# A hybrid attention and convolution layer on eight cores: weights converted by DMAs, a place of its own for the second unit's x, attention products on GpSimd, new order tables

## The chip, the cores and the metric

The kernel runs on the 8 cores of one Trainium2 chip. Each core computes its own part of the batch, and nothing passes between cores. The metric is the device time of the slowest core, in microseconds. A core has TensorE (matmuls, into eight banks of PSUM), VectorE, ScalarE and GpSimd (called POOL in the profile), SyncE (SP) that issues DMAs, and 16 DMA engines. Instructions of one engine run in program order; engines wait for each other by semaphores.

## The reference

One layer over x (tokens by 1024), then a final RMSNorm:

```python
h = rms_norm(x, norm_g)
proj = h @ w_in                       # 2816 columns
q, k, v, g_attn, u_conv, g_conv = split(proj)
attn = windowed_gqa(q, k, v, sink)    # |t-s| <= 128, distance penalty, 8 heads, 2 kv heads
val, gate = split(u_conv)
conv = silu(layer_norm(depthwise31(val * sigmoid(gate)) + dw_b))
mix = concat([attn * silu(g_attn), conv * silu(g_conv)])
return rms_norm(x + mix @ w_out, final_g)
```

x_prompt is 8 x 4096 tokens and x_sample 2 x 16384. Each core takes one prompt sequence and a quarter of a sample sequence, 8192 tokens, with a halo of 128 tokens at either end of a segment.

## The kernel before

**Units and windows.** The tokens are handled in *windows* of 512 (16 of them, four query blocks of 128 each). The projections run over *units* of 512 tokens that lie 128 further on, 17 of them, unit 0 being a halo. For each unit x: `ldt` loads the transposed x (fp32, 2 MB) into the one tile XT; `sq` (ScalarE) squares it in four pieces, `ss` (TensorE) sums them, `rstd` (VectorE) makes the reciprocal root by integer shift and two Newton steps on a 128x128 tile (lines 658 to 671), `rb` (TensorE, line 380) spreads it over all partitions, `xn` (VectorE, L728, 8 instructions) writes the scaled bf16 XN. Then come eight-product chunks on TensorE: `k`, `v` (L414), `gl`/`gv` (the two halves of the GLU), `q`, `ga` (attention gate, L423), `gc` (convolution gate); k, gl, gv, q and gc have line 372. ScalarE takes them out of PSUM or makes the tanh of a gate (`ke ve gt qe gat gct`), VectorE finishes a gate (`gu` L757 into HB, `gad` into SGA and `gcd` into SGC, both L739).

For each window: scores `sc` (L442) in bank pair 6 and 7, exponential `ex` (L599), product with the distance table `mu` (VectorE, L762), `pv` (L453), division by the sum `pd` (VectorE, L768 to L773, into the fp32 tile TO), product with the attention gate `ma` (VectorE, L783), transpose `tr` (L462), copy `mt`. Beside it 16 small DMAs (stage `R`) copy HB four times shifted, `cv` (L473) is the convolution, `ya`, `yb` (ScalarE) and `yp` (GpSimd, L875) take it out, `sb` sums, `lnd` (VectorE) makes the layer norm's scale, `lnr` and `lnm` spread it, `td`, `ta`, `y` (VectorE, L825) apply it with the swish, and `z` (GpSimd, L883) multiplies by SGC. Last the output products `oa`, `ob` (L506) in banks 0 and 1, residual `od` (L832), norm `oq op of`, and store `st`; `xl` loads the residual's x into one of two buffers XTOK.

**What sets the order.** Five tables written out by hand, PE_ORDER, ACT_ORDER, DVE_ORDER, POOL_ORDER and SP_ORDER, each the program of one engine for one period, and the FIRST tables for the three periods ahead. `name@b` is a PSUM bank. In period p the window stages work on window p, the output on window p - 1, the projections on unit p + 2, the squares on unit p + 3; `+1` moves a stage to the next period's number, `-1` back. `walk` (L85) makes the lists, `bank_uses` (L118) the waits for free banks.

**Weights.** They lie in HBM as fp32, eleven megabytes w0 to w10 for w_in (w0: k and v; w1 to w4: one pair gl, gv each; w5, w6: q; w7, w8: ga; w9, w10: gc) and four, w11 to w14, for w_out. SP loads each into one of five places (R twice, PT, XTOK, T1; lines 244 to 254, 312 to 318) that are otherwise idle in the head; GpSimd casts it to bf16 (L859) or, for w_out, scales it by 0.5 or 0.25 as well (L862), and a place is loaded again when its cast is done. TensorE waits for casts at first use (L163 to L168, L391). ScalarE's first window stages wait for the last cast, since the places are needed (L589, L621).

The distance tables ET are made ahead of everything by ScalarE (25 activations, L524 to L538) and VectorE (L682 to L688).

## Time and profile before

| | |
|---|---|
| median of 3 runs | 1361.59 us (1361.27 to 1364.2) |
| the profiled execution, its own time | 1361.91 us |
| its span, first to last instruction | 1360.4 us |
| spans of the eight cores | 1354.0 to 1360.4 us |
| mean granted TensorE clock of the cores | 0.972 to 0.974 |
| HBM read, written, a core | 85.66 MB, 33.55 MB |

Times in the profile are microseconds from the start of the span of the slowest core. An engine's busy time counts its instructions, so two engines' times overlap. A wait is named by the instruction that ended it. Some matmul records are missing, so a group of eight may show as seven.

### The profile page before, as it was taken

The numbers are of one execution on the slowest core, as the hardware profiler recorded it, in microseconds if no ns is written. First come the engines' busy times: TensorE is split into PE (matmuls) and PEld (weight loads), VectorE is DVE, ScalarE is ACT, GpSimd is POOL, SyncE is SP. The second block draws the span as 40 slices with busy tenths as digits, with TensorE's granted clock in tenths as the row PEclk, the third lists the DMA queues.
The fourth block names the chain that finished last, engine by engine and source line by source line (L and its number), as shares of the span: only waits on it lengthen the run. The fifth ranks groups of instructions, "written<-read, shape, count | busy, mean of one in ns | idle before, by whom it ended". The sixth has DMA issues, their size and how long they took to land.

```text
span 1360.4 us, 28636 instructions; the slowest of 8 cores (1354.0 to 1360.4 us)
## 1 busy us (share of the span) xinstructions
PE 1194.4 (88%) x9599; PEld 594.8 (44%) x9744; DVE 892.8 (66%) x1773; ACT 700.6 (52%) x1029; POOL 231.1 (17%) x283
## 2 busy tenths in 40 slices
PE   1676899999999999999999999999999999999744
PEld 0332444444444544444444444444444445444321
DVE  6324577676858586776858586776768585866652
ACT  3213464555555464655556554745555555646431
POOL 5333011111211111111112111111112111111120
PEclk9888899999999999999999999999999999999968
DMA  8653233434241434434341424334342414324212
GB/s 259 226 158 93 79 82 125 128 125 128 75 134 47 170 82 143 109 125 129 103 133 59 151 61 155 98 130 123 125 129 90 126 49 162 81 94 98 84 41 93
DMA packets 77470, 156.47 MB, mean 115 GB/s; under 512 B 7440, under 2 KB 42512, under 8 KB 75408
## 3 DMA queue, kind: packets, MB, share of 16 engines
q1 hardware_dynamic: 77328, 154.63, 37.4%
q8 instruction: 82, 1.34, 0.4%
q14 instruction: 60, 0.49, 0.1%
HBM read 85.66 MB, written 33.55 MB: 88 GB/s over the span
## 4 chain that ended last, share of the span: by engine, by line
PE 72%; DVE 11%; issue 7%; ACT 7%; POOL 1%; DMA 1%; DVEq 0%; ACTq 0%; POOLq 0%; SPq 0%
PE ps L372 28%; PE ps L506 16%; PE ps L423 7%; PE ps L473 6%; PE ps L453 3%; PE ps L442 3%; PE ps L380 3%; PE ps L414 2%; ACT sb_TH L644 2%; DVE sb_XN L728 2%; ACT sb_T L646 2%; DVE sb_SGC L739 1%; DVE sb_T L813 1%; ACT sb_PT L599 1%; PE ps L401 1%
## 5 line engine op out<-in xcount | busy, mean ns | idle before, releaser
L372 PE MATMUL ps<-sb_XN,sb_Wp 128*128 128x512 bf16 x2165 | 514.5, 383 | 40.2 <-DVE sb_SGA L739 19.4
L372 PEld LDWEIGHTS ps<-sb_XN,sb_Wp 128*128 128x128 bf16 x2248 | 208.8, 98 | 280.7 <-issue 52.7
L599 ACT ACTIVATE sb_PT<-ps 128x1024 bf16<-128x1024 f32 x188 | 191.8, 1020 | 90.0 <-PE ps L442 85.7
L506 PE MATMUL ps<-sb_Wo,sb_MTA 128*128 128x512 bf16 x465 | 127.2, 387 | 45.7 <-DVE sb_SGC L739 24.9
L757 DVE SCALAR_TENSOR_TENSOR sb_HB<-sb_TH,ps 128x512 bf16<-128x512 f32 x68 | 46.6, 686 | 153.8 <-PE ps L372 149.9
L883 POOL TENSOR_TENSOR sb_MTC<-sb_T,sb_SGC 128x512 bf16<-128x512 f32 x64 | 74.2, 1159 | 402.1 <-DVE sb_T L825 402.1
L762 DVE TENSOR_TENSOR sb_PT<-sb_PT,sb_ET 128x1024 bf16<-128x1024 bf16 x192 | 130.9, 688 | 10.4 <-ACT sb_PT L599 10.2
L506 PE MATMUL ps<-sb_Wo,sb_MTC 128*128 128x512 bf16 x512 | 133.9, 385 | 0.0
L832 DVE TENSOR_TENSOR sb_XTOK<-ps,sb_XTOK 128x1024 f32<-128x1024 f32 x64 | 78.2, 1221 | 78.4 <-PE ps L506 73.6
L651 ACT ACTIVATE sb_TH<-sb_XTOK 128x1024 bf16<-128x1024 f32 x64 | 67.5, 1055 | 116.5 <-DVE sb_XTOK L832 116.5
L473 PE MATMUL ps<-sb_R,sb_DG 128*32 128x512 bf16 x2048 | 123.4, 383 | 1.5 <-DVE sb_XTOK L832 1.5
L423 PE MATMUL ps<-sb_Wp,sb_XN 128*128 128x512 bf16 x497 | 112.7, 379 | 1.0 <-issue 0.2
L838 DVE SCALAR_TENSOR_TENSOR sb_XTOK<-sb_XTOK,sb_SS,sb_fgb 128x1024 f32<-128x1024 f32 x64 | 82.1, 1283 | 36.3 <-POOL sb_SS L891 36.3
L888 POOL TENSOR_SCALAR sb_SS<-sb_SS 128x1 f32<-128x1 f32 x64 | 22.2, 347 | 482.6 <-ACT sb_TH L651 482.6
L728 DVE SCALAR_TENSOR_TENSOR sb_XN<-sb_XT,sb_ng,ps 128x512 bf16<-128x512 f32 x136 | 94.2, 737 | 7.7 <-PE ps L380 7.7
L506 PEld LDWEIGHTS ps<-sb_Wo,sb_MTA 128*128 128x128 bf16 x512 | 43.9, 99 | 101.9 <-issue 63.3
L555 ACT ACTIVATE sb_XSQ<-sb_XT 128x1024 bf16<-128x1024 f32 x68 | 71.4, 1059 | 31.4 <-DMA sb_XT<-xT 31.4
L442 PE MATMUL ps<-sb_QT,sb_KT 64*128 64x512 bf16 x384 | 75.8, 391 | 6.5 <-ACT sb_PT L599 6.5
L623 ACT ACTIVATE sb_T<-ps,sb_cvec 128x512 f32<-128x512 f32 x64 | 44.0, 687 | 72.4 <-PE ps L473 72.4
L644 ACT ACTIVATE sb_TH<-sb_T,sb_cvec 128x512 f32<-128x512 f32 x64 | 51.9, 811 | 56.3 <-DVE sb_T L819 53.2
L584 ACT ACTIVATE sb_TH<-ps 128x512 f32<-128x512 f32 x68 | 40.3, 593 | 78.4 <-PE ps L372 78.3
L453 PEld LDWEIGHTS ps<-sb_VP,sb_PT 128*128 128x128 bf16 x1536 | 62.3, 98 | 37.1 <-issue 18.8
(90 smaller groups left out, 1454.4 us busy)
## 6 DMA issues: line engine op xcount, KB each, us to landing
sb_R<-sb_HB SPq DMA_DIRECT2D x256, 135.0 KB, 3.1
sb_XT<-xT SPq DMA_DIRECT2D x16, 2048.0 KB, 9.8
sb_XTOK<-xtok SPq DMA_DIRECT2D x64, 512.0 KB, 3.6
y<-sb_XTOK SPq DMA_DIRECT2D x64, 512.0 KB, 3.1
sb_R<-w_in SPq DMA_DIRECT2D x4, 1024.0 KB, 15.2
sb_PT<-w_in SPq DMA_DIRECT2D x3, 1024.0 KB, 17.6
sb_XT<-xT SPq DMA_DIRECT2D x2, 1024.0 KB, 9.2
sb_XTOK<-w_in SPq DMA_DIRECT2D x2, 1024.0 KB, 20.1
```

The source lines that it names most:

```text
L372: m = t.matmul(P, lhsT=Wp[:, kc, c0:c0 + 128], rhs=XN[:, kc, x0:x0 + 512], start=(kc == 0), stop=(kc == KC - 1))
L423: m = t.matmul(P, lhsT=XN[:, kc, i * 128:(i + 1) * 128], rhs=Wp[:, kc, 1792:2304], start=(kc == 0), stop=(kc == KC - 1))
L442: m = t.matmul(PS[b + g], lhsT=KT[rows, kv_tile(x, i, kb), :], rhs=QT[rows, :, 128 * i:128 * i + 128], start=True, stop=True)
L453: m = t.matmul(P[:, a * 65:(a + 1) * 65], lhsT=PT[:, i % 2, kb, g, a * 128:(a + 1) * 128], rhs=VP[:, kv_tile(x, i, kb), g, :], start=(kb = ...
L473: m = t.matmul(P[32 * q:32 * q + 32, :], lhsT=DG[:, 4 * q + c, m8, :], rhs=R[:, q, c, 4 * m8:4 * m8 + 512], start=(m8 == 0), stop=(m8 == 7 ...
L506: m = t.matmul(PS[b + half], lhsT=MT[:, kc % 4, i * 128:(i + 1) * 128], rhs=Wo[:, kc, half * 512:half * 512 + 512], start=(kc == 0), stop= ...
L599: a.activation(out=PT[:, i % 2, kb, :, :], in_=PSA[:, b:b + 2, :], func=AF.Exp, scale=0.125, bias=kbias[:, kcol:kcol + 1] if edge else 0.0 ...
L644: a.activation(out=th, in_=T1[:, c, :], func=AF.Tanh, scale=cvec[:, 12 + c:13 + c], bias=cvec[:, 16 + c:17 + c])
L728: o = v.scalar_tensor_tensor(out=XN[:, kc, 128:640], in0=XT[:, kc, :], scalar=ng[:, kc:kc + 1], in1=P, op0=ALU.mult, op1=ALU.mult)
L762: v.tensor_tensor(out=PT[:, i % 2, kb, :, :], in0=PT[:, i % 2, kb, :, :], in1=ET[:, kb, :, :], op=ALU.mult).then_inc(s_pt, 1)
L832: v.tensor_tensor(out=XTOK[:, n % 2, :], in0=PSA[:, b:b + 2, :].rearrange("p a b -> p (a b)"), in1=XTOK[:, n % 2, :], op=ALU.add).then_inc ...
L838: v.scalar_tensor_tensor(out=XTOK[:, n % 2, :], in0=XTOK[:, n % 2, :], scalar=SS[:, sc:sc + 1], in1=fgb[:], op0=ALU.mult, op1=ALU.mult).th ...
```

## The change

1. **Weights by converting DMAs.** GpSimd no longer casts: it issues, for each weight, a DMA that reads fp32 and writes bf16 straight into Wp or Wo (for w_in, 8 runs of 256 elements in each of 128 partitions). w0 waits until x of unit 0 is in, w5 until x of unit 1, w11 until x of unit 2. The five places, the cast semaphore and the waits for the last cast go. The scalings of w_out move: 0.5 into the activation that copies v, 0.25 into the layer norm's scale and shift for the affine part.
2. **x of unit 1** goes to XR, which is R's memory, straight behind x of unit 0. The R copies of unit 1 wait until it is used up.
3. **The distance tables** are made by a stage `et`: on ScalarE behind the squares of unit 0, on VectorE behind xn of unit 0.
4. **`ma` moves** from VectorE to GpSimd, with waits for SGA and TO in both directions.
5. **All tables are new**, with other banks.

```diff
@@ PE_ORDER and others: replaced
+PE_ORDER = """
+    rb@4 cv0@3 sc02@6 cv1@2 sc10@6 oa0@0 sb0@3 ob0 sc11@6 v@4 sc12@6 oa1@0 pv00@5 ob1 k@4 pv01@5
+    gl0@2 sc20@6 pv10@5 gv0@0 tr0@5 sc21@6 gl1@1 gv1@4 sc22@6 oa2@0 pv11@5 ob2 sb1 gl2@2 gv2@4
+    sc30@6 tr1@5 oa3@0 sc31@6 ob3 gl3@2 gv3@4 cv2@0 sc32@6 pv20@5 cv3@1 pv21@5 sb2 ss0@4 q0@2 sb3
+    ss1 tr2@5 q1@0 ss2 pv30@5 ss3 q2@1 q3@2 lnm@0 lnr@3 ga0@1 pv31@5 ga1@2 ga2@4 tr3@5 gc0@1
+    sc00+1@6 ga3@2 gc1@4 gc2@1 sc01+1@6 gc3@0
+"""
+ACT_ORDER = """
+    gct3-1 ex01 ya0 ex02 yb0 ya1 ex10 yb1 ex11 oq0 ve ex12 ke oq1 gt0 ex20 sq0 sq1 mt0 ex21 gt1 ex22
+    oq2 gt2 ex30 mt1 ex31 oq3 gt3 ya2 ex32 yb2 ya3 yb3 sq2 qe0 sq3 mt2 qe1 qe2 qe3 gat0 ta0 gat1
+    gat2 mt3 ta1 gct0 ex00+1 ta2 gat3 gct1 ta3 gct2
+"""
+DVE_ORDER = """
+    y3-1 gcd2-1 xs gcd3-1 xn0 xn1 xn2 xn3 mu01 od0 mu02 mu10 mu11 of0 pd00 od1 mu12 pd01 pd10 of1
+    gu0 mu20 mu21 gu1 mu22 pd11 od2 gu2 of2 mu30 mu31 od3 gu3 of3 pd20 mu32 pd21 lnd rstd pd30 td0
+    pd31 gad0 y0 td1 gad1 gad2 td2 y1 gcd0 td3 y2 gad3 gcd1 mu00+1
+"""
+POOL_ORDER = """
+    z3-1 yp0 yp1 op0 ma00 ma01 op1 ma10 ma11 op2 op3 yp2 ma20 yp3 ma21 ma30 ma31 z0 z1 z2
+"""
+SP_ORDER = """
+    ldt st0 xl2 st1 xl3 st2 xl0+1 st3 R xl1+1
+"""
+PE_FIRST = (
+    "ss0@4 ss1 ss2 ss3",
+    "rb@3 k@0 v@1 gl0@2 gv0@5 gl1@6 gv1@7 ss0@4 ss1 ss2 ss3 gl2@0 gv2@1 gl3@2 gv3@5",
+    "rb@3 k@6 v@7 gl0@0 gv0@1 gl1@2 gv1@5 gl2@6 gv2@7 gl3@0 gv3@1 ss0@4 ss1 ss2 ss3 q0@2 q1@5 q2@6 q3@7 "
+    "ga0@0 ga1@1 ga2@2 ga3@5 gc0@0 gc1@1 gc2@2 gc3@3")
+ACT_FIRST = (
+    "sq0 sq1 sq2 sq3 et",
+    "sq0 sq1 sq2 sq3 ke ve gt0 gt1 gt2 gt3",
+    "ke ve sink gt0 sq0 gt1 sq1 gt2 sq2 gt3 sq3 qe0 qe1 qe2 qe3 gat0 gat1 gat2 gat3 gct0 gct1 gct2 gct3")
+DVE_FIRST = (
+    "rstd",
+    "xn0 xn1 xn2 xn3 xs+1 et gu0 gu1 rstd gu2 gu3",
+    "xn0 xn1 xn2 xn3 gu0 gu1 gu2 gu3 half rstd gad0 gad1 gad2 gad3 gcd0 gcd1 gcd2 gcd3")
+POOL_FIRST = (
+    "w0 w1 w2 w3 w4 w5 w6 w7 w8 w9 w10",
+    "w11 w12 w13 w14",
+    "")
+SP_FIRST = (
+    "ldt ldt+1 c",
+    "",
+    "ldt R")
...
+        XR = R[:, :, :, :].rearrange("p a b c -> p (a b c)").bitcast(F32)[:, 0:KC * 512].rearrange("p (k c) -> p k c", k=KC)
+        def x_of(u):
+            return XR if u == 1 else XT
...
-                        released(h, ("rb", x - 1, ()))
-                        h.dma_start(out=XT[:, :, :], in_=xT_d[seg, :, :, 512 * j + 256:512 * j + 768]).then_inc(s_xt, 16)
+                        if x >= 2:
+                            released(h, ("rb", 0 if x == 2 else x - 1, ()))
+                        h.dma_start(out=x_of(x)[:, :, :], in_=xT_d[seg, :, :, 512 * j + 256:512 * j + 768]).then_inc(s_xr if x == 1 else s_xt, 16)
...
-                if stage in first_use:
-                    t.wait_ge(s_cast, first_use[stage])
+                for n in first_use.get(stage, ()):
+                    t.wait_ge(s_w[n], 16)
...
-                                 in_=P.rearrange("p (a d) -> p a d", a=8), func=AF.Copy).then_inc(release(("v", x, ())), 1)
+                                 in_=P.rearrange("p (a d) -> p a d", a=8), func=AF.Copy, scale=0.5).then_inc(release(("v", x, ())), 1)
...
+                    v.wait_ge(s_half, 1)
+                    v.tensor_scalar(out=cvec[:, 4:12], in0=cvec[:, 4:12], scalar1=0.25, scalar2=None,
                                     op0=ALU.mult).then_inc(s_half, 1)
...
+                    if kind == "gad" and x >= 2:
+                        v.wait_ge(s_ma, 8 * (x - 2) + 2 * ix[0] + 2)
...
+                    if x or i:
+                        v.wait_ge(s_ma, 8 * x + 2 * i + g - 1)
                     v.tensor_tensor(out=TO[:, g, :].rearrange("p (a d) -> p a d", a=4), in0=Ov[:, :, 0:64],
...
-            for n in range(15):
-                at, before = place_of(n)
-                g.wait_ge(s_w[at], 16 * (before + 1))
-                if n < 11:
-                    g.tensor_copy(out=Wp[:, :, 256 * n:256 * n + 256],
-                                  in_=places[at].rearrange("p (k c) -> p k c", k=KC)).then_inc(s_cast, 1)
...
+                if kind == "w":
+                    if x == 0:
+                        g.wait_ge(s_xt, 32)
+                    elif x == 5:
+                        g.wait_ge(s_xr, 16)
+                    elif x == 11:
+                        g.wait_ge(s_xt, 48)
+                    if x < 11:
+                        g.dma_start(out=Wp[:, :, 256 * x:256 * x + 256],
+                                    in_=win_d[x, :, :].rearrange("p (k c) -> p k c", k=KC)).then_inc(s_w[x], 16)
+                    else:
+                        g.dma_start(out=Wo[:, 2 * (x - 11):2 * (x - 11) + 2, :],
+                                    in_=wout_d[x - 11, :, :].rearrange("p (k c) -> p k c", k=2)).then_inc(s_w[x], 16)
...
+                elif kind == "ma":
+                    i, h = ix
+                    if 4 * x + i >= 2 and h == 0:
+                        wz, iz = divmod(4 * x + i - 2, 4)
+                        filled(g, ("tr", wz, (iz,)))
+                    released(g, ("pv", x, ix))
+                    released(g, ("ga", x + 1, (i,)))
+                    g.tensor_tensor(out=MA[:, i % 2, 256 * h:256 * h + 256], in0=TO[:, h, :],
+                                    in1=SGA[:, i, 256 * h:256 * h + 256], op=ALU.mult).then_inc(s_ma, 1)
```

## Rows read from the trace of the kernel before

**Rows 1.** The page: busy time and share of each engine.
```profile
PE 1194.4 (88%) x9599; PEld 594.8 (44%) x9744; DVE 892.8 (66%) x1773; ACT 700.6 (52%) x1029; POOL 231.1 (17%) x283
```

**Rows 2.** Stretches: us, busy PE, PEld, DVE, ACT, POOL; clock; DMA share; GB/s.
```profile
75.10:126.90 51.80, 38.88 (x219) 18.07 (x225) 14.51 (x21) 13.43 (x21) 21.48 (x4) 0.96 0.55 165
126.90:209.30 82.40, 72.52 (x594) 35.39 (x604) 51.18 (x112) 44.99 (x62) 7.71 (x9) 0.90 0.23 67
...
511.15:586.50 75.35, 71.98 (x593) 35.95 (x602) 53.25 (x109) 42.79 (x62) 11.30 (x16) 1.00 0.39 114
...
1264.10:1360.40 96.30, 50.36 (x370) 24.92 (x373) 46.79 (x83) 29.10 (x42) 14.39 (x23) 0.78 0.22 77
```

**Rows 3.** Waits: engine, line, releaser: total us, times, longest.
```profile
PE ps L506 <- DVE sb_SGC L739: 24.9, 15, 1.9
...
PE ps L372 <- DVE sb_SGA L739: 19.4, 19, 5.0
```

**Rows 4.** Timeline of the head: start, us, engine, line, instruction.
```profile
16.45 3.88 ACT L555 ACTIVATE sb_XSQ<-sb_XT 128x1024 bf16<-128x1024 f32 x4
...
21.23 1.89 POOL L859 CAST sb_Wp<-sb_R 128x2048 bf16<-128x2048 f32 x1 [1.13 <-DMA sb_R<-w_in]
21.40 1.80 DVE L658 TENSOR_SCALAR sb_NWT<-sb_VR 128x128 int32<-128x128 int32 x1
...
24.56 1.98 DVE L670 SCALAR_TENSOR_TENSOR sb_RSC<-sb_NWA,sb_RSC 128x128 f32<-128x128 f32 x1 [0.23 <-DVE sb_NWA L667]
...
27.43 1.79 DVE L670 SCALAR_TENSOR_TENSOR sb_RSC<-sb_NWA,sb_RSC 128x128 f32<-128x128 f32 x1
...
37.15 3.57 PE L372 MATMUL ps<-sb_XN,sb_Wp 128*128 128x512 bf16 x8 [5.73 <-DVE sb_XN L728]
```

**Rows 5.** DMAs of the first 30 us: packets and rate; issues, KB, us to landing.
```profile
DMA packets 3803, 7.69 MB, mean 256 GB/s; under 512 B 822, under 2 KB 3126, under 8 KB 3162
...
sb_XT<-xT SPq DMA_DIRECT2D x2, 1024.0 KB, 9.2
```

**Rows 6.** Groups by form, 511.15 to 586.53: busy us, mean ns, idle before.
```profile
L883 POOL TENSOR_TENSOR sb_MTC<-sb_T,sb_SGC 128x512 bf16<-128x512 f32 x4 | 4.6, 1160 | 25.5 <-DVE sb_T L825 25.5
...
L783 DVE TENSOR_TENSOR sb_MA<-sb_TO,sb_SGA 128x256 bf16<-128x256 f32 x8 | 3.4, 421 | 0.3
...
L670 DVE SCALAR_TENSOR_TENSOR sb_RSC<-sb_NWA,sb_RSC 128x128 f32<-128x128 f32 x2 | 0.6, 293 | 0.2
...
L658 DVE TENSOR_SCALAR sb_NWT<-sb_VR 128x128 int32<-128x128 int32 x2 | 0.5, 226 | 0.2
```

**Rows 7.** Timeline: from unit 0's last sum to unit 1's first product.
```profile
59.66 0.29 DVE L707 TENSOR_SCALAR sb_VR<-ps 128x128 f32<-128x128 f32 x1 [2.51 <-PE ps L401]
...
69.56 5.36 DVE L728 SCALAR_TENSOR_TENSOR sb_XN<-sb_XT,sb_ng,ps 128x512 bf16<-128x512 f32 x8 [1.75 <-PE ps L380]
...
75.54 3.00 PE L372 MATMUL ps<-sb_XN,sb_Wp 128*128 128x512 bf16 x7 [6.11 <-DVE sb_XN L728]
```

**Rows 8.** Timeline of PE: spreads of the root in three periods, and products.
```profile
134.80 2.07 PE L380 MATMUL ps<-sb_RSC,sb_SEL 128*128 128x128 f32 x8
...
202.53 1.05 PE L380 MATMUL ps<-sb_RSC,sb_SEL 128*128 128x128 f32 x8
...
576.27 3.61 PE L372 MATMUL ps<-sb_XN,sb_Wp 128*128 128x512 bf16 x16 [0.92 <-DVE sb_SGA L739]
579.72 1.05 PE L380 MATMUL ps<-sb_RSC,sb_SEL 128*128 128x128 f32 x8
```

**Rows 9.** Timeline: scaling of w_out on POOL and VectorE beside it.
```profile
118.35 5.36 POOL L862 TENSOR_SCALAR sb_Wo<-sb_XTOK 128x2048 bf16<-128x2048 f32 x1
...
118.56 5.23 DVE L661 TENSOR_SCALAR sb_RSC<-sb_NWT 128x128 int32<-128x128 int32 x1
```

**Rows 10.** Timeline of VectorE: the copy of XN in the head and in a period.
```profile
67.39 0.42 DVE L719 COPY sb_XN<-sb_XN 128x1024 bf16<-128x1024 bf16 x1
...
579.99 0.97 DVE L719 COPY sb_XN<-sb_XN 128x1024 bf16<-128x1024 bf16 x1
```

More of the change, by code:

```diff
@@ L260, in build_nc @@
         s_const = {n: sem("c_" + n) for n in ("ng", "dww", "cvec", "kb", "id", "id32", "sink", "fg")}
-        s_w, s_cast = [sem("w%d" % i) for i in range(5)], sem("wcast")
+        s_w = [sem("w%d" % i) for i in range(15)]
         s_memset, s_iota, s_dg = sem("memset"), sem("iota"), sem("dg")
@@ L554, in scalar_program @@
                         a.wait_ge(s_ssq, 3 * x + p - 1 if p else 3 * x)
-                    a.activation(out=XSQ[:, p % 2, :, :], in_=XT[:, 2 * p:2 * p + 2, :], func=AF.Square).then_inc(s_xsq, 1)
+                    a.activation(out=XSQ[:, p % 2, :, :], in_=x_of(x)[:, 2 * p:2 * p + 2, :], func=AF.Square).then_inc(s_xsq, 1)
                 elif kind == "ke":
```

137 lines of the change are left out of this document (47 added, 90 removed).

## The prediction

> **What bounds the kernel now.** I read the engine shares first, then the stretches, then the waits, then the timeline at both ends. TensorE is busy 88% of the span, VectorE 66%, ScalarE 52%, GpSimd 17% [rows 1]. By stretches [rows 2] the time is three things. (a) A head: no projection runs before 37.15 [rows 4], unit 0 takes 38 us, unit 1 nearly 52, and the stretch of the first attention window (126.9 to 209.3) is still loose, with a granted clock of 0.90. (b) Fourteen almost equal periods of 75.4 us with TensorE busy 72.0; the clock is 1.00 there. (c) A tail of 96 us, half of it idle, a chain of latencies. In the periods two waits of TensorE stand out [rows 3]: before the first output product for the last gate tile (SGC), 24.9/15 = 1.66 us each, and before the last gate projections for the last SGA tile; without the one 5.0 us wait of the head that is 14.4/18 = 0.80 us each. Together 2.46 us a period: VectorE gets through too late a cluster of layer norm, gates, y, and attention products. So the periods can fall to about 75.4 - 2.46 = 72.9 us and not below; their matmuls aren't touched.
>
> **Head, unit 0.** The squares begin at 16.45, after 25 exponentials [rows 4]. They now go first, but x lands only when it did (its halves took 9.2 us in the median, one behind the other [rows 5]), and the first activation has the table load ahead of it. I take 0.3 us. The reciprocal root behind them has three operations of 1.80, 1.98 and 1.79 us [rows 4]; the same forms take 0.23 and 0.29 in a quiet stretch [rows 6]. Each of the three began while a GpSimd cast of a weight was running. The casts are gone: 4.8 us less. The first projection comes at 37.15 - 5.1 = 32.0. If making the transfers' descriptors on GpSimd blocks VectorE as a cast does, this 4.8 is 0; I take all, and keep the 0 for the range. The Trainium skill (SBUF — State Buffer, Who interferes with whom) says that VectorE and GpSimd share a port pair held by one of them for a whole instruction, and that descriptors made on GpSimd starve under some VectorE operations; by it part of the 4.8 us could come back as later weights.
>
> **Head, unit 1.** Before, its squares, reciprocal root and scaling followed unit 0's last projection: reciprocal root from 59.66, scaling at 69.56, first product at 75.1 [rows 7]. Now its x has its own place, so squares (ScalarE) and root (VectorE) run beside unit 0's gl/gv products. The mask tables move behind unit 0's scaling on both engines, 8 x 0.6 = 5 us, which VectorE does while TensorE multiplies. From 32.0: k at the lower clock level, 1.2 GHz, 8 x 0.43 = 3.5 (seven took 3.00 [rows 7]), v 1.9, eight chunks of 1.73 (sixteen products in 579.72 - 576.27 = 3.45 [rows 8]) 13.8; the four sums of squares 0.9; and some 2.2 us of waiting, since the third square waits for the first sum and the evacuation of k stands behind the fourth square on ScalarE, with all banks in use. That is 54.3. Then spreading the root 1.1, scaling 5.36 [rows 7], handoffs 0.25: first product of unit 1 at 61.0 where it was 75.1, 14.1 us earlier in all.
>
> **Head, unit 1 to the first window.** Before, 75.1 to 134.80 (the root of unit 2 spread [rows 8]) was 59.7 us. In it VectorE stood 5.2 us in one small operation beside a 5.36 us GpSimd scaling of w_out [rows 9], and TensorE waited 5.0 us for it [rows 3]; the four sums of unit 2 stood between q and ga, each with a wait. Now: k 3.5, v 1.9, eight chunks 13.8, sums with two waits 3.4, q, ga, gc 12 x 1.73 = 20.8, two score pairs with an exponential between them 2.0: 45.4. So that spread comes at 106.4, 28.4 us earlier.
>
> **Are the weights there?** The trace has no transfer issued by GpSimd and none that converts. Lower bound: such a megabyte moves like the loads of the first 30 us, 256 GB/s [rows 5], 4.1 us. Upper bound: GpSimd makes it ready at the pace of its slowest instruction over 2048 elements a partition, 5.4 us [rows 9], or conversion halves the rate, 8.2 us. Issue begins when x of unit 0 is in, about 15; the x of unit 1 shares the engines, so add 8 us. At 4.1 us the fifth weight is in at 15 + 8 + 20.5 = 43.5, and its product is due at 47 to 49; the eleventh at 68, due at 99. At 8.2 they are in at 64 and 113: the fifth is 15 us late, and the eleventh, due by then at 114, is not: +15 us. I take the lower one, being nearest in kind (same engines, same bytes), so +0. The Trainium skill (DMA: Bandwidth & Descriptors, Anatomy of one DMA) fits such a transfer as 2.0 us plus bytes over 436e3 per us, 4.4 us a megabyte; by it nothing is late either. What queues behind a slow weight: GpSimd's own later work (yp, ma) and, through w11's wait for the third x, w_out; that is due only at the first output product, after 165.
>
> **First window.** From one spread to the next it took 202.53 - 134.80 = 67.7 us [rows 8]. It has no output products (8 x 1.73 = 13.8 us less than a period), so at full clock 72.9 - 13.8 = 59; before, the granted clock was 0.90 [rows 2], part of it at 1.2 GHz. With little idle time ahead of it now I take 61.5: 6.2 us earlier. Head in all: 28.4 + 6.2 = 34.6.
>
> **Periods.** Eight products of 421 ns leave VectorE [rows 6], 3.4 us of 53. They go to GpSimd; there a 512-wide product of the same types takes 1160 ns [rows 6], so a 256-wide one some 0.6, 4.8 us a period, with GpSimd at 11.3 us busy before [rows 2]. Each adds 0.2 us to the path pd, ma, tr, and may wait behind a cast or z (1.16). I walked the new order from the last sum of y on (PE durations as above): tr of block 3 is due 14.1 us after it and its product is ready at 12.4; gate banks are needed 1.2 to 2.1 us after they are free; z3 is ready at 26.6, needed at 29.0; the scaled x ready at 30.7, needed at 33.1. Each wait ends at least 1.2 us before its use, so the two waits go: 14 x 2.46 = 34.4. Against it: a VectorE operation with two SBUF inputs or a copy that meets a GpSimd one is held until that ends (the XN copy took 0.97 us under a z, 0.42 in the head [rows 10]). Eight new GpSimd products meet such an operation perhaps every second time, 8 x 0.5 x 0.4 = 1.6 us of VectorE a period, mostly within the slack; I charge 0.2 a period, 2.8. On SP's queue the R copies still follow the last gv and cv3, and have the whole gate stretch, over 20 us, before cv0. The Trainium skill (GPSIMD Engine Reference, Engine selection) would keep two-input products on VectorE since GpSimd is about twice as slow; the rows (some 600 against 421 ns) agree in direction, and by that rule alone the move loses 1.4 us a period, 20 in all, and the time would be 1316. Here VectorE's time at that place is what TensorE waits for, and GpSimd's isn't.
>
> **Tail.** Same layer norm, gate, output chain and the same two buffers for the residual. I take 0, with 3 us either way. The new scalings (v by 0.5, one 8-wide product) cost nothing: they ride on existing operations or run once beside products.
>
> **Sum.** The profiled execution is 1361.9 us (span 1360.4 and 1.5 around it), 0.3 above the median 1361.6. 1361.9 - 34.6 - 34.4 + 2.8 = 1295.7; as a median 1296. About 0.2% (2.7 us) is what a measurement of this kernel can tell from no change.
>
> **Rivals.**
> 1. The periods don't get shorter: GpSimd's products, held by and holding VectorE, put a wait for MA (before tr) or still for SGC in the place of the old ones. For it: 1.2 us of slack is two such meetings, and the table has to hold for all engines at once. Against: VectorE loses 3.4 us of work in just that stretch. Time 1296 + 32 = 1328; half of it 1312. Chance 0.18. The rule of the GPSIMD page above is a case of it, with its 1316.
> 2. The weights come late in the head, or the root of unit 0 is still held: +5 to +15, 1301 to 1311. For it: no row shows such a transfer. Chance 0.13.
> 3. Better than that: no meetings, a shorter tail, first window at 59: 1296 - 2.8 - 3 - 2.5 = 1288, down to 1284. Chance 0.08.
> 4. Slower than before: descriptors for 1024 pieces of a weight are made so slowly that the weight stream is the head. With P us a weight, the eleventh is in at 15 + 11P and due at 99; it loses all 66 us from P = 13.7 on. At P = 20 it is 136 us late: 1296 + 136 = 1432. Against: no GpSimd instruction of the head takes over 5.4 us. Chance 0.03.
> 5. Weights are fetched but the early projection isn't reached because the unit stays bound by x (head gains only 10): 1320. Chance 0.05.
>
> **Numbers.** My forecast has 0.53. The range takes in rivals 1, 2, 3 and 5: 1284 to 1329. Faster 0.95, same 0.01, slower 0.04 (rival 4 and what I don't see).
>
> **What would show it.** First projection at 32, unit 1 at 61, first spread for unit 2 at 106; no casts on GpSimd, and L658 at 0.2 us in the head; weights landing by 45 (fifth) and 70 (eleventh). In the periods 72.9 to 73.2 us, no wait of TensorE for SGC or SGA, VectorE at some 50 us. It is wrong if the period stays above 74.5, if TensorE waits for MA or for a weight, or if the tail grows past 99 us.

## The result, and the profile after

The changed kernel takes 1298.38 us (median of 4 runs, 1296.61 to 1300.04), the kernel before in the same comparison 1361.98 us (4 runs, 1361.27 to 1364.2): ratio 0.953, 95% interval 0.9512 to 0.9549. The forecast was 1296, its range 1284 to 1329. The total is close; of the reasons behind it several are not what the runs show, and misses of both signs partly cancelled. The profiled execution took 1300.04 us, its slowest core (6) has a span of 1298.5 us.

The page of the changed kernel, its shares of busy time and three groups of it (answers to [rows 1, 5, 6]):

```profile
PE 1210.3 (93%) x9744; PEld 586.2 (45%) x9744; DVE 840.6 (65%) x1646; ACT 693.5 (53%) x1029; POOL 290.5 (22%) x411
...
L892 POOL TENSOR_TENSOR sb_MA<-sb_TO,sb_SGA 128x256 bf16<-128x256 f32 x128 | 103.5, 808 | 406.0 <-DVE sb_TO L777 402.9
...
sb_Wp<-w_in POOLq DMA_DIRECT2D x11, 512.0 KB, 32.5
...
sb_Wo<-w_out POOLq DMA_DIRECT2D x4, 512.0 KB, 29.2
```

TensorE is busy 93% of the span where it was 88%, GpSimd has the new products, and a weight now needs some 30 us from issue to landing, with up to eleven in flight at once (eleven are issued by 28.2 us on core 6, the four of w_out from 51.8 on). The KB of these rows count what arrives.

**Where the time went.** The yardstick is the start of the spread of the root over the partitions (the first of eight matmuls that read RSC: L369, or L380 before), once a unit. It cuts each core's span at the same places. The table has the profiled execution of each kernel, means over its eight cores: the spread of units 0, 1 and 2; the first window (spread of unit 2 to that of unit 3; in brackets the longest of a core); the 13 periods from there to the last spread, divided by 13; the tail behind the last spread; the longest span. The run's median stands first; it and every mean leave out executions in which one die ran over 1% longer than the other at a lower granted clock (one each of e1, e2, e5, e6, e11 and e12).

| kernel | median us | unit 0 | unit 1 | unit 2 | first window | period | tail | longest |
|---|---|---|---|---|---|---|---|---|
| before | 1362.0 | 27.4 | 64.5 | 130.9 | 67.9 (68.3) | 75.43 | 177.8 | 1360.4 |
| changed | 1298.4 | 24.7 | 56.5 | 109.3 | 63.0 (68.1) | 73.10 | 168.6 | 1298.5 |
| e1 products back on VectorE | 1297.4 | 24.6 | 56.9 | 109.4 | 62.7 (65.7) | 73.11 | 169.0 | 1293.9 |
| e2 before + products on GpSimd | 1368.0 | 27.5 | 64.9 | 132.2 | 67.1 (68.2) | 75.61 | 178.8 | 1365.9 |
| e3 old order of SP | 1301.4 | 24.6 | 55.6 | 109.0 | 62.6 (65.6) | 73.10 | 173.8 | 1298.6 |
| e4 exponentials first | 1296.1 | 24.6 | 57.3 | 109.8 | 62.3 (65.8) | 73.10 | 167.9 | 1294.6 |
| e5 squares behind ex22 | 1292.2 | 24.3 | 54.7 | 107.7 | 61.7 (61.7) | 73.10 | 168.2 | 1289.8 |
| e6 x of unit 1 in XT | 1297.8 | 25.6 | 60.1 | 113.8 | 62.2 (63.4) | 73.10 | 169.0 | 1298.6 |
| e7 = e4 + e5 | 1294.3 | 24.5 | 55.3 | 108.7 | 61.7 (61.8) | 73.10 | 168.6 | 1294.5 |
| e8 weights ungated | 1292.9 | 24.6 | 55.8 | 108.7 | 63.0 (65.5) | 73.10 | 167.8 | 1292.4 |
| e9 before + new period tables | 1316.7 | 27.2 | 63.7 | 128.8 | 62.7 (63.9) | 73.08 | 169.1 | 1315.0 |
| e10 old head tables | 1309.1 | 24.2 | 61.2 | 121.7 | 62.6 (65.6) | 73.10 | 168.7 | 1306.5 |
| e11 = e5 + e8 | 1291.2 | 24.3 | 55.2 | 108.1 | 61.8 (61.9) | 73.10 | 168.0 | 1289.9 |
| e12 oa0 early | 1295.6 | 24.1 | 55.4 | 108.3 | 63.2 (65.3) | 73.07 | 169.3 | 1294.0 |

From before to changed, in the mean of the cores: head 21.6, first window 4.9, periods 13 x 2.335 = 30.4, tail 9.2 (of which the fourteenth period 2.3), together 66.0. The slowest core gains 61.9 only, mainly because core 6 has a first window of 68.1 us while six of the eight have 61.7. Within one kernel the head and the first window differ between cores by several us and the period by hundredths, so the mean of the cores reads effects that the slowest core hides. It has a scatter of its own: five kernels with the same head tables and gates (changed, e1, e3, e5, e12) spread unit 2 at 107.7 to 109.4, so a difference of under 2 us there is not read as an effect. The period can be read to hundredths.

**The head.** Timeline of core 0 of the changed kernel, the core from which the forecast's rows were read, VectorE and then TensorE (start, length, instruction):

```profile
21.18 0.23 DVE L646 TENSOR_SCALAR sb_NWT<-sb_VR 128x128 int32<-128x128 int32 x1
...
22.64 0.29 DVE L658 SCALAR_TENSOR_TENSOR sb_RSC<-sb_NWA,sb_RSC 128x128 f32<-128x128 f32 x1
...
23.83 0.29 DVE L658 SCALAR_TENSOR_TENSOR sb_RSC<-sb_NWA,sb_RSC 128x128 f32<-128x128 f32 x1
```

```profile
32.04 3.57 PE L361 MATMUL ps<-sb_XN,sb_Wp 128*128 128x512 bf16 x8 [5.73 <-DVE sb_XN L725]
35.41 2.97 PE L403 MATMUL ps<-sb_Wp,sb_XN 128*128 128x128 bf16 x32
...
46.82 0.29 PE L390 MATMUL ps<-sb_XSQ,sb_onesb 128*32 128x128 bf16 x8 [1.20 <-ACT sb_XSQ L547]
47.77 0.40 PE L390 MATMUL ps<-sb_XSQ,sb_onesb 128*32 128x128 bf16 x8 [0.65 <-ACT sb_XSQ L547]
48.25 8.51 PE L361 MATMUL ps<-sb_XN,sb_Wp 128*128 128x512 bf16 x32
56.59 1.05 PE L369 MATMUL ps<-sb_RSC,sb_SEL 128*128 128x128 f32 x8
63.37 3.15 PE L361 MATMUL ps<-sb_XN,sb_Wp 128*128 128x512 bf16 x7 [5.72 <-DVE sb_XN L725]
```

The three operations that took 1.80, 1.98 and 1.79 us [rows 4] now take 0.23, 0.29 and 0.29, the price that the quiet rows had given [rows 6]. The first projection is at 32.04, where the forecast had 32.0, and the first product of unit 1 at 63.37, where it had 61.0: 5.1 and 11.7 us ahead of before. On core 6, the slowest, both come 1.5 us later (33.57 and 64.85), since its x lands at 16.45 and not at 14.93.

**The periods.** Two views of core 0 over the same stretch of some ten periods (9.5 before, 9.85 changed), first TensorE's waits of the kernel before, then the windows (us; busy time of PE, PEld, DVE, ACT, POOL; clock; DMA share; GB/s) of before and of the changed kernel:

```profile
PE ps L506 <- DVE sb_SGC L739: 16.6, 10, 1.9
PE ps L372 <- DVE sb_SGA L739: 9.6, 12, 1.0
```

```profile
400.00:1120.00 720.00, 685.98 (x5601) 342.48 (x5680) 513.05 (x1043) 411.81 (x596) 108.55 (x151) 1.00 0.38 112
```

```profile
400.00:1120.00 720.00, 720.00 (x5901) 349.23 (x5900) 500.80 (x984) 415.86 (x609) 165.72 (x237) 1.00 0.40 120
```

TensorE waited 26 of 720 us for gate tiles before (the 34 us that its busy time leaves are too many, since some 80 matmul records are missing: 5601 beside 5680 weight loads). Now it is busy for all 720, at full clock, and the view of its waits is empty there. 73.1 us is its own work; the other new tables tried (e9, e12) have 73.08 and 73.07.

### The profile page after: what moved, and what is told of

Same layout as the page of the kernel before. It is cut to its first block, busy times and chain, and to the rows that moved or that the text cites. A ratio compares the mean times of both kernels' runs of the same rounds, so it can differ in the third digit from the quotient of the medians.

```text
span 1298.5 us, 29074 instructions; the slowest of 8 cores (1286.5 to 1298.5 us)
## 1 busy us (share of the span) xinstructions
PE 1210.3 (93%) x9744; PEld 586.2 (45%) x9744; DVE 840.6 (65%) x1646; ACT 693.5 (53%) x1029; POOL 290.5 (22%) x411
## 4 chain that ended last, share of the span: by engine, by line
PE 90%; DVE 3%; DMA 3%; ACT 2%; issue 2%; POOL 0%; SPq 0%; DVEq 0%; POOLq 0%; ACTq 0%
PE ps L361 38%; PE ps L495 17%; PE ps L412 9%; PE ps L462 9%; PE ps L431 5%; PE ps L442 4%; PE ps L369 4%; PE ps L403 2%; DMA sb_XT<-xT 2%; PE ps L451 1%; DVE sb_XN L725 1%; PE ps L474 1%; PE ps L390 1%; DVE sb_XTOK L827 1%; ACT sb_XSQ L547 1%
## 5 line engine op out<-in xcount | busy, mean ns | idle before, releaser
L361 PE MATMUL ps<-sb_XN,sb_Wp 128*128 128x512 bf16 x2248 | 523.5, 383 | 11.6 <-DVE sb_XN L725 11.5
L892 POOL TENSOR_TENSOR sb_MA<-sb_TO,sb_SGA 128x256 bf16<-128x256 f32 x128 | 103.5, 808 | 406.0 <-DVE sb_TO L777 402.9
L495 PE MATMUL ps<-sb_Wo,sb_MTA 128*128 128x512 bf16 x512 | 135.4, 388 | 16.0 <-POOL sb_MTC L883 9.2
L412 PE MATMUL ps<-sb_Wp,sb_XN 128*128 128x512 bf16 x512 | 118.2, 379 | 0.0
L833 DVE SCALAR_TENSOR_TENSOR sb_XTOK<-sb_XTOK,sb_SS,sb_fgb 128x1024 f32<-128x1024 f32 x64 | 81.9, 1280 | 28.5 <-POOL sb_SS L901 28.4
L883 POOL TENSOR_TENSOR sb_MTC<-sb_T,sb_SGC 128x512 bf16<-128x512 f32 x64 | 74.1, 1157 | 109.6 <-DVE sb_T L820 109.6
L725 DVE SCALAR_TENSOR_TENSOR sb_XN<-sb_XT,sb_ng,ps 128x512 bf16<-128x512 f32 x128 | 85.6, 740 | 2.9 <-PE ps L369 2.9
L875 POOL CAST sb_YY<-sb_T 128x512 bf16<-128x512 f32 x64 | 39.6, 619 | 192.4 <-ACT sb_T L611 192.4
L495 PEld LDWEIGHTS ps<-sb_Wo,sb_MTC 128*128 128x128 bf16 x512 | 50.8, 99 | 62.6 <-issue 3.8
L442 PEld LDWEIGHTS ps<-sb_VP,sb_PT 128*128 128x128 bf16 x1536 | 59.5, 98 | 35.0 <-issue 19.1
L462 PEld LDWEIGHTS ps<-sb_R,sb_DG 128*32 128x32 bf16 x2048 | 48.9, 96 | 56.9 <-issue 12.6
L564 ACT ACTIVATE sb_QT<-ps 128x512 bf16<-128x512 f32 x64 | 38.2, 597 | 67.2 <-PE ps L361 67.2
```

The costliest lines, as they stand in the source:

```text
L361: m = t.matmul(P, lhsT=Wp[:, kc, c0:c0 + 128], rhs=XN[:, kc, x0:x0 + 512], start=(kc == 0), stop=(kc == KC - 1))
L412: m = t.matmul(P, lhsT=XN[:, kc, i * 128:(i + 1) * 128], rhs=Wp[:, kc, 1792:2304], start=(kc == 0), stop=(kc == KC - 1))
L442: m = t.matmul(P[:, a * 65:(a + 1) * 65], lhsT=PT[:, i % 2, kb, g, a * 128:(a + 1) * 128], rhs=VP[:, kv_tile(x, i, kb), g, :], start=(kb = ...
L462: m = t.matmul(P[32 * q:32 * q + 32, :], lhsT=DG[:, 4 * q + c, m8, :], rhs=R[:, q, c, 4 * m8:4 * m8 + 512], start=(m8 == 0), stop=(m8 == 7 ...
L495: m = t.matmul(PS[b + half], lhsT=MT[:, kc % 4, i * 128:(i + 1) * 128], rhs=Wo[:, kc, half * 512:half * 512 + 512], start=(kc == 0), stop= ...
L725: o = v.scalar_tensor_tensor(out=XN[:, kc, 128:640], in0=x_of(x)[:, kc, :], scalar=ng[:, kc:kc + 1], in1=P, op0=ALU.mult, op1=ALU.mult)
```

## The experiments

### What shortened the periods: the move, or the tables?

The forecast said: VectorE is too late with the gates, eight products leave it, so the waits go. e1 takes that move back and keeps the rest of the change; e2 makes it alone; e9 keeps the whole kernel before, head, casts and all, and changes the periods' tables alone.

e1:
```
 DVE_ORDER: ... pd00 ma00 od1 mu12 pd01 ma01 pd10 ma10 ... pd11 ma11 ... pd20 ma20 mu32 pd21 ma21 ... pd30 ma30 td0 pd31 ma31 gad0
-POOL_ORDER: z3-1 yp0 yp1 op0 ma00 ma01 op1 ma10 ma11 op2 op3 yp2 ma20 yp3 ma21 ma30 ma31 z0 z1 z2
+POOL_ORDER: z3-1 yp0 yp1 op0 op1 op2 op3 yp2 yp3 z0 z1 z2
-                    g.tensor_tensor(out=MA[...], in0=TO[...], in1=SGA[...], op=ALU.mult)
+                    v.tensor_tensor(out=MA[...], in0=TO[...], in1=SGA[...], op=ALU.mult)
```

> The changed kernel with the attention-and-gate products back on VectorE, each behind its pd; the new tables otherwise kept. Question: do the shorter periods (73.07 us where the kernel before had 75.4) come from the move to GpSimd or from the new order? Theory A (the move is needed): VectorE gets 8 x 0.42 = 3.4 us of work back in each period, the slack of 1.2 to 2.4 us in my walk is used up, waits for SGC or SGA or MA come back, the period is 74.5 to 75.5 and the time 1298 + 14 x 1.4 to 2.4 = 1318 to 1332. Theory B (the order of the tables is what counts): the period stays at 73.0 to 73.4 and the time at 1297 to 1303; GpSimd no longer touches VectorE's operations. The head stays as it is in both.

Measured: 1297.4 us, ratio 0.9522 (0.9506 to 0.9538), the changed kernel's 0.953 within its interval; period 73.11, and TensorE waits for nothing in those ten periods. Theory A falls.

e2:
```
-DVE_ORDER of before: ... pd00 mu11 ma00 mu12 of1 pd01 gu0 ma01 ...
+DVE_ORDER: the same without the eight ma
-POOL_ORDER: z2-1 z3-1 yp0 op0 op1 op2 yp1 op3 yp2 yp3 z0 z1
+POOL_ORDER: z2-1 z3-1 yp0 op0 ma00 op1 ma01 ma10 ma11 op2 yp1 op3 yp2 ma20 yp3 ma21 ma30 z0 ma31 z1
```

> The kernel before with only the attention-and-gate products moved to GpSimd, the old tables and the old head kept. If taking 3.4 us a period off VectorE is enough by itself (theory A), the waits for SGC and SGA shrink by 1 to 2 us a period and the time is 1333 to 1348. If the order is what counts (theory B), the old order gives little: products on GpSimd stand behind the output additions and casts there, tr waits for MA instead, and the time is 1355 to 1370. Head and the root of unit 0 (three operations of 1.8 us) as before in both.

Measured: 1368.0 us, ratio 1.004 (1.0026 to 1.0054): slower by some 6 us, where theory A wanted a gain; the periods are 0.18 us longer, not shorter. The time is B's, though the reason that I had written for B is not seen: TensorE's waits over the same ten periods are nearly the old ones:

```profile
PE ps L506 <- DVE sb_SGC L742: 14.0, 10, 1.5
PE ps L372 <- DVE sb_SGA L742: 9.5, 10, 1.3
```

e9:
```
-PE_ORDER, ACT_ORDER, DVE_ORDER, POOL_ORDER, SP_ORDER of before
+PE_ORDER, ACT_ORDER, SP_ORDER of the changed kernel; DVE_ORDER and POOL_ORDER of e1
```

> The kernel before, with its head, weights, casts and places for x as they were, but with the changed tables of the periods (PE, ACT, DVE, SP; the attention-and-gate products stay on VectorE). What the tables are worth alone. Theory (the tables carry the periods and the shorter tail, the head's work carries the head): spread of unit 2 at 128 to 134 as before, periods 73.1, tail 167 to 170: 1362 - 14 x 2.37 - 8 = 1318 to 1325. Rival: GpSimd's later casts or the old head hold the first window as well, and the time is 1325 to 1335.

Measured: 1316.69 us, ratio 0.9669 (0.9652 to 0.9686). Periods 73.08, tail 169.1 and the spread of unit 2 at 128.8 are the first theory's, and the first window is 62.7, so the old head and casts don't hold it. So the tables of the periods, with nothing else of the change, give some 45 of the 63.6 us.

Why the move by itself gives nothing is seen on VectorE at the turn of a period. Timeline of the kernel before, core 0, TensorE and then VectorE:

```profile
504.34 1.05 PE L380 MATMUL ps<-sb_RSC,sb_SEL 128*128 128x128 f32 x8
...
509.16 0.81 PE L506 MATMUL ps<-sb_Wo,sb_MTA 128*128 128x512 bf16 x3 [1.60 <-DVE sb_SGC L739]
```

```profile
504.61 0.97 DVE L719 COPY sb_XN<-sb_XN 128x1024 bf16<-128x1024 bf16 x1
505.50 0.68 DVE L825 SCALAR_TENSOR_TENSOR sb_T<-sb_TH,sb_T 128x512 f32<-128x512 f32 x1
506.10 0.67 DVE L739 SCALAR_TENSOR_TENSOR sb_SGC<-sb_TH,ps 128x512 bf16<-128x512 f32 x1
506.70 1.39 DVE L728 SCALAR_TENSOR_TENSOR sb_XN<-sb_XT,sb_ng,ps 128x512 bf16<-128x512 f32 x2
508.02 0.68 DVE L739 SCALAR_TENSOR_TENSOR sb_SGC<-sb_TH,ps 128x512 bf16<-128x512 f32 x1
```

and of the changed kernel, again TensorE and then VectorE:

```profile
540.50 1.05 PE L369 MATMUL ps<-sb_RSC,sb_SEL 128*128 128x128 f32 x8
...
545.85 1.02 PE L495 MATMUL ps<-sb_Wo,sb_MTA 128*128 128x512 bf16 x4
```

```profile
540.77 0.61 DVE L715 COPY sb_XN<-sb_XN 128x1024 bf16<-128x1024 bf16 x1 [0.43 <-PE ps L361]
541.47 0.69 DVE L739 SCALAR_TENSOR_TENSOR sb_SGC<-sb_TH,ps 128x512 bf16<-128x512 f32 x1
542.07 5.35 DVE L725 SCALAR_TENSOR_TENSOR sb_XN<-sb_XT,sb_ng,ps 128x512 bf16<-128x512 f32 x8
```

The first output product is written into the PSUM bank in which the last gate's result lies (bank 2 before, bank 0 now), so it waits until VectorE has made the gate tile from it. Before, this last gate tile stood on VectorE behind the copy, a y, another gate tile and the first scaling of x, and was ready 508.70 - 504.34 = 4.4 us after the spread. The first output product was due 1.60 us ahead of 509.16, 3.2 us after the spread. Now the y and the other gate tile are done before the copy and the scaling is behind: the tile is ready 1.7 us after the spread and the product comes 5.3 us after it. None of the eight moved products stands in that stretch. The other wait has a like cause. VectorE's own waits over the ten periods, the kernel before and then e2:

```profile
DVE sb_SGA L739 <- ACT sb_TH L576: 18.8, 10, 1.9
```

```profile
DVE sb_SGA L742 <- ACT sb_TH L576: 18.3, 10, 1.9
```

VectorE stood 1.9 us a period in its fixed order before a gate tile whose tanh ScalarE had not made, with y and layer norm work queued behind, and taking products off it doesn't change that. In the changed kernel this wait isn't among VectorE's waits of the stretch. The banks differ there too: before, gc2 took bank 3 straight from the last attention gate ga3, while in the new table ga3 lies in bank 2, which is next used by a convolution of the following period.

### Which table? The output product's place in TensorE's

```
-PE_ORDER: rb@4 cv0@3 sc02@6 cv1@2 sc10@6 oa0@0 sb0@3 ...
+PE_ORDER: rb@4 cv0@3 sc02@6 oa0@0 cv1@2 sc10@6 sb0@3 ...
```

> The changed kernel with the first output product of a period moved forward in TensorE's table, by a convolution and a score pair (2.7 us), to about the place that it had before. Theory: the wait for the last gate tile (SGC, 1.66 us a period before) went because TensorE was given other work ahead of that product, not because VectorE has less to do; so 0.5 to 2 us of it come back, the period is 73.6 to 75 and the time 1305 to 1325. Rival: VectorE's new order (both gate tiles ahead of the scaling of x) has that tile ready in time anyway: period 73.1 to 73.3, time 1297 to 1301.

Measured: 1295.6 us, ratio 0.9513 (0.9496 to 0.953), period 73.07. My theory fell; the rival's period holds (its time, 1297 to 1301, was a little high). The timeline of e12, core 0, TensorE and then VectorE:

```profile
535.22 1.05 PE L369 MATMUL ps<-sb_RSC,sb_SEL 128*128 128x128 f32 x8
...
538.37 1.04 PE L495 MATMUL ps<-sb_Wo,sb_MTA 128*128 128x512 bf16 x4
```

```profile
536.18 0.69 DVE L739 SCALAR_TENSOR_TENSOR sb_SGC<-sb_TH,ps 128x512 bf16<-128x512 f32 x1
```

The product is due 3.15 us after the spread, as before, and the tile is ready after 1.65. Its bank is the same as in the changed kernel. So the place of this product in TensorE's table wasn't needed; the 2.7 us by which VectorE's order brings the tile forward (4.4 less 1.65) are more than the 1.66 of the wait. VectorE's old order inside the new tables was not run. For SGA no edit was run at all, so how far it is ScalarE's order (when the tanh comes), VectorE's (what stands behind it) or the change of bank stays open.

### The head: own place, order of the sums, exponentials, gates of the weights

e10, the order of unit 0's and unit 1's squares and sums as before, with the banks of before, all else of the change kept:
```
-PE_FIRST: ... gv1@7 ss0@4 ss1 ss2 ss3 gl2@0 ... | ... gv3@1 ss0@4 ss1 ss2 ss3 q0@2 ...
+PE_FIRST: ... gl3@2 gv3@0 ss0@4 ss1 ss2 ss3 | ... q0@0 q1@1 ss0@4 q2@2 q3@3 ss1 ga0@0 ga1@1 ss2 ...
 (ACT_FIRST and DVE_FIRST of before to match, with the exponentials where the change has them)
```

> The changed kernel with the head tables of before for TensorE, ScalarE and VectorE (sums of squares behind all products of unit 0, and between q and ga of unit 1; fewer banks); weights by DMA, no casts and the own place of x of unit 1 stay. What the places of the squares and sums in the head are worth. Theory (the order gives a good part of the head's gain, as my forecast had it for unit 1): the first product of unit 1 comes 6 to 10 us later than in the changed kernel (64.9), and the spread of unit 2 at 118 to 126: time 1308 to 1316. Rival (the casts were what held the head): the spread of unit 2 is at 110 to 114 and the time 1298 to 1303.

Measured: 1309.1 us, ratio 0.9616 (0.96 to 0.9631). Unit 2 is spread at 121.7, 12.4 us later than in the changed kernel: more than half of the head's 21.6. Order and banks went back together, so this is the worth of both. The first product of unit 1 is 6.2 us later on core 0 (69.56) and 3.2 on core 6, where 6 to 10 was expected; the rest comes in unit 1. The chain of waits of its core 6 passes through a square four times in unit 1 (at 91.98, 97.63, 105.06 and 110.69), where TensorE goes on only when ScalarE has made it (start, length, what):

```profile
91.98 1.06 ACT sb_XSQ L547
...
110.69 1.06 ACT sb_XSQ L547
```

e6, the x of unit 1 in the one place again, behind unit 0's scaling:
```
-            return XR if u == 1 else XT
+            return XT
-    "ldt ldt+1 c",  "",
+    "ldt c",  "ldt",
```

> The changed kernel with the x of unit 1 loaded into the one place of x again, behind the scaling of unit 0 (which ends at 33.3). Theory: the load takes 8 to 14 us beside the weight transfers, so the squares of unit 1 start at 42 to 47 instead of 38, the root comes 5 to 10 us later and with it the first product of unit 1 (64.9 in the changed kernel); the spread of unit 2 is 5 to 10 us later, the time 1303 to 1308. Rival: unit 0's products end only at 58 anyway, so the load is hidden: time 1297 to 1301.

Measured: 1297.8 us, ratio 0.9533 (0.9519 to 0.9547), the rival's time; but unit 1 is spread 3.6 and unit 2 4.5 us later in the mean of the cores, a little less than the theory wanted. The longest first window was 63.4 there, not 68.1, and that hid it. By the slowest core the second place for x is worth nothing in these runs, by the mean of the cores about 4.5 us in the profiled executions and 2.1 us over all executions (mean span 1293.7 against 1291.6).

e4, exponentials and mask tables ahead of unit 0's squares again:
```
-    "sq0 sq1 sq2 sq3 et",                    "rstd", "xn0 xn1 xn2 xn3 xs+1 et gu0 ...
+    "et sq0 sq1 sq2 sq3",                    "et rstd", "xn0 xn1 xn2 xn3 xs+1 gu0 ...
```

> The changed kernel with the distance exponentials and mask products first again on ScalarE and VectorE, ahead of the squares and the root of unit 0. In the head ScalarE waits for x until 16.45 to 17, and then still for a table load of 1.28 us. Theory: the exponentials fit under that wait (before, 25 of them ended at 16.4), so nothing of unit 0 is later, the table load hides, and ScalarE's later stretch (34 to 38 us, where it stood 11.4 us behind VectorE) is free: first projection 33.5 to 32.3, spread of unit 2 1.5 to 4 us earlier, time 1294.5 to 1297. Rival: the exponentials' masks meet GpSimd's building of the diagonal tables, the squares come later by 2 to 4 us and the time is 1299 to 1302.

Measured: 1296.08 us, ratio 0.951 (0.9494 to 0.9526). ScalarE on core 0, first the changed kernel, then e4:

```profile
14.93 1.28 ACT L547 ACT_TABLE_LOAD   x1 [14.93 <-DMA sb_XT<-xT]
16.22 3.90 ACT L547 ACTIVATE sb_XSQ<-sb_XT 128x1024 bf16<-128x1024 f32 x4
```

```profile
8.73 1.28 ACT L517 ACT_TABLE_LOAD   x1 [8.73 <-DVE sb_MTA L665]
...
16.60 3.88 ACT L547 ACTIVATE sb_XSQ<-sb_XT 128x1024 bf16<-128x1024 f32 x4
```

The exponentials end just when the changed kernel starts its squares, so that part of the change gains nothing: the spread of unit 0 is at 24.7 and 24.6, unit 2 at 109.3 and 109.8. The time lies in the theory's range, but the earlier spread that was to bring it did not come, so this is luck; the rival's later squares did not come either. The slowest core's first window is shorter (65.8 and 68.1), and this edit does nothing there that I can show.

e8, the three waits of GpSimd ahead of the weight transfers taken out:
```
-                    if x == 0:
-                        g.wait_ge(s_xt, 32)
-                    elif x == 5:
-                        g.wait_ge(s_xr, 16)
-                    elif x == 11:
-                        g.wait_ge(s_xt, 48)
```

> The changed kernel with the weight transfers issued at once, without waiting for x. What the order of the transfers is worth: the weights now share the DMA engines with the x of unit 0. Theory: x of unit 0 and with it the first projection is later by a good part of one weight stream, 5 to 12 us, and the weights are in earlier, which nobody needs (TensorE waited for none): time 1302 to 1310. Rival: x is ahead in the queues anyway, or the early weights help unit 0: 1296 to 1299. It also shows how fast a transfer issued by GpSimd is with nothing ahead of it.

Measured: 1292.91 us, ratio 0.9493 (0.9481 to 0.9505). Both of my cases missed: x of unit 0 is not late (spread at 24.6, with the waits at 24.7), and the time is 5.5 us below the changed kernel. The issue comes only 5 us earlier, since GpSimd builds other tables until 12 us (core 6):

```profile
12.07 9.82 POOL L855 DMA_DIRECT2D sb_Wp<-w_in  x11
```

The first half of x is in by then, and the fifth weight lands no earlier (52.7 against 52.1 on core 6). Unit 2 comes 0.6 us earlier in the mean, which is within the scatter, and the longest first window is 65.5 rather than 68.1. The waits protect nothing that these runs show. Why the slowest core gains that much was not settled.

### The first window, and the tail

e5:
```
-ACT_ORDER: ... gt0 ex20 sq0 sq1 mt0 ex21 gt1 ex22 oq2 ...
+ACT_ORDER: ... gt0 ex20 mt0 ex21 gt1 ex22 sq0 sq1 oq2 ...
```

> The changed kernel with the first two squares of the next x moved on ScalarE from between ex20 and mt0 to behind ex22. Theory: in the first window these squares wait for the x of unit 3 (4.9 us on core 6), the exponentials of block 2 and mt0 stand behind them, and that makes the first window 68.1 us on core 6 and 65.3 on core 0, where core 1 (x there in time) has 61.7. With the edit it is 61 to 63 on all cores, the periods stay at 73.07 and the slowest core comes in 3.5 to 6.5 us earlier: 1292 to 1295. Rival: the fallen clock of that stretch, or something else of the first window, sets its length and the wait only hides it: window 66 to 68, time 1297 to 1300. A third way: in the periods the squares are now late for the four sums before q, and the period grows by 0.2 to 0.6 us, time 1300 to 1307.

Measured: 1292.2 us, ratio 0.9487 (0.9475 to 0.95). The first window is 61.7 on all eight cores, the period unchanged. e7 and e11, which keep the edit, have 61.7 to 61.9 on all cores; every kernel without it has a core at 63.4 or more. Core 6 of the changed kernel, ScalarE and TensorE, and the window from 130 to 140:

```profile
125.67 1.02 ACT L589 ACTIVATE sb_PT<-ps 128x1024 bf16<-128x1024 f32 x1
131.59 2.00 ACT L547 ACTIVATE sb_XSQ<-sb_XT 128x1024 bf16<-128x1024 f32 x2 [4.91 <-DMA sb_XT<-xT]
133.50 0.58 ACT L601 ACTIVATE sb_MTA<-ps 128x512 bf16<-128x512 bf16 x1
133.98 1.01 ACT L589 ACTIVATE sb_PT<-ps 128x1024 bf16<-128x1024 f32 x1
```

```profile
135.13 0.61 PE L431 MATMUL ps<-sb_QT,sb_KT 64*128 64x512 bf16 x2 [3.43 <-ACT sb_PT L589]
```

```profile
130.00:140.00 10.00, 6.57 (x34) 2.70 (x33) 2.65 (x6) 4.91 (x6) 0.67 (x1) 0.73 0.03 9
```

and core 1, whose x came in time:

```profile
124.24 2.00 ACT L547 ACTIVATE sb_XSQ<-sb_XT 128x1024 bf16<-128x1024 f32 x2 [0.53 <-DMA sb_XT<-xT]
```

```profile
130.00:140.00 10.00, 9.06 (x64) 3.87 (x66) 4.13 (x8) 3.90 (x6) 0.67 (x1) 1.00 0.01 2
```

A square whose result nobody needs for 20 us waits for a transfer in ScalarE's order, and exponentials that TensorE needs now stand behind it. TensorE idles, its granted clock falls to 0.73 (part of the time at 1.2 instead of 2.4 GHz), and 6.4 us are gone. Which cores are hit changes from run to run. The shortest that this window gets is 61.7 us. Of the median's gain of 6.2 us not all need be this: unit 2 is spread 1.6 us earlier in e5's profile, within the scatter of the head.

e3:
```
-    ldt st0 xl2 st1 xl3 st2 xl0+1 st3 R xl1+1
+    ldt st0 st1 xl2 xl3 st2 xl0+1 st3 R xl1+1
```

> The changed kernel with the old order of SP's queue in the periods (st0 st1 xl2 xl3 instead of st0 xl2 st1 xl3). Theory: the 6 us that the tail lost come from this, because in the last window the load of the tokens of block 2 no longer stands behind the store of block 1, and od2 waited 6.7 us for it before and 1.5 after. Then the tail goes back to about 173 to 175 us, the periods stay at 73.07, and the time is 1302 to 1305. Rival: the tail is shorter because the work before od2 is (order of VectorE, GpSimd's share); then od2 waits longer but the time is 1297 to 1300.

Measured: 1301.35 us, ratio 0.955 (0.9536 to 0.9565); tail 173.8 where it was 168.6, periods as they were; the time is just under the 1302 to 1305 of the theory. VectorE's wait for the tokens in the last window, on core 0 of the changed kernel and then of e3 (before, it was 4.8):

```profile
DVE sb_XTOK L827 <- DMA sb_XTOK<-xtok: 1.8, 1, 1.8
```

```profile
DVE sb_XTOK L827 <- DMA sb_XTOK<-xtok: 5.2, 1, 5.2
```

So 5.1 of the tail's 9.2 us come from one swap on SP's queue: the load of the last window's third block no longer stands behind the store of the second. The wait itself is 3.4 us of them. With the period's 2.3 that leaves 1.7 us of the tail unexplained.

### Edits together

e7 and e11:
```
e7:  the edits of e4 and of e5
e11: the edits of e5 and of e8
```

> The two edits before together: the distance exponentials first, and the squares behind ex22. If both theories hold their gains add, since one lies ahead of the spread of unit 2 and the other behind it: 1288 to 1293. If the head's gain moves the x of unit 3 no earlier (it is loaded behind unit 2's scaling), the first window keeps what the edit of the squares gives and no more. Rival: only one of the two counts, and the time is that of the better one.

> The changed kernel with the squares behind ex22 and the weight transfers issued at once. Both edits alone gave 1292.3 and 1292.9 against 1298.4. Theory: both act on the first window of the slowest core (the late x of unit 3), so they overlap: 61.7 on all cores, and the time is 1290 to 1293. Rival: the weights issued at once also start the head earlier, and the gains add: 1286 to 1289.

Measured: e7 1294.25 us (ratio 0.9501, 0.9488 to 0.9513), above the 1288 to 1293 of its theory and no better than e5 alone, as the unchanged head of e4 would have it. e11 1291.2 us (0.9486, 0.9471 to 0.9501): the gains of e5 and e8 overlap. e5 and e11 can't be told apart, and either beats the changed kernel by 6 to 7 us.

## Why the prediction came close, and where its steps failed

**Periods: right size, wrong cause.** I took 14 x 2.46 less 2.8, 31.6 us; measured are 2.33 a period, 32.7 for 14. But the step "eight products leave VectorE, so the two waits go" failed: the tables without the products (e1, e9) give all of it, the products without the tables (e2) lose 6 us. I had counted VectorE's work in the stretch where the order of four operations, and a wait for ScalarE, set the time. VectorE was busy 53 of 75 us [rows 2]; at such a share a late tile is first a question of order. Rival 1, that the periods stay, was false for the same reason: it too hung on the products.

**The charge.** GpSimd's product takes 0.81 us in the mean and 0.67 in the median (I estimated 0.6). The 1.6 us of VectorE a period behind the charge are mis-sized: over 720 us VectorE is busy 528.42 us in e1 and 500.80 in the changed kernel, 27.6 us or 2.8 a period less, where eight products of 421 ns are 3.4. Part of that gap is only in the records, since a product and its successor overlap by some 0.08 us. The other operations' lengths summed over ten periods of core 0 are 54.1 us a period in e1 and 54.5 in the changed kernel: they got 0.4 us longer. The row of e1:

```profile
400.00:1120.00 720.00, 720.00 (x5901) 349.29 (x5900) 528.42 (x1065) 416.96 (x610) 100.40 (x157) 1.00 0.39 120
```

None of it reaches TensorE, so the 2.8 us charged in the sum were 0. The Trainium skill (GPSIMD Engine Reference, Engine selection) puts such products at about twice VectorE's time on GpSimd. Here it is 0.81 against 0.42 us, and the trace agrees; the 1316 us that I had drawn from the rule alone did not come, as TensorE waits for neither. The Trainium skill's advice to leave the products where they were would have cost nothing. TensorE waits for MA in the last window alone (two waits, 4.5 us on core 0; before, with the products on VectorE, 4.7).

**Unit 0.** The 4.8 us for the root are confirmed, and the descriptors made on GpSimd didn't bring a slow operation back in that place. On core 0 the squares start at 16.22, 0.23 us earlier (0.3 forecast), and the first projection at 32.04 (32.0). This step is right on the core that it was read from, and what moves it on core 6 is its later x. The 0.23 us in front of the squares don't show in the mean of the cores when the exponentials go first again (e4).

**Unit 1 and unit 2.** 14.1 us earlier at unit 1's first product was the forecast, 11.7 is measured on core 0. The 2.4 us between are v with 2.97 us for 1.9 (1.1) and the last 32 products with 8.51 us where 6.91 is their length at full clock (1.6; the granted clock of core 0 was 0.91 from 40 to 60); TensorE's waits for squares, 1.85 us, are a little under the 2.2 foreseen. The next leg took 109.49 - 63.37 = 46.1 us, with 45.4 forecast. The order of the sums with its banks is the greater part of the head's gain (12.4, e10), the place of x a smaller one (4.5, e6); the two may overlap, so they don't add up with the casts' share, of which the 2.7 us at unit 0's spread are the part that is seen by itself; casts alone were not taken back in a run.

**Weights.** Here a term that the sum had at 0 failed. The fifth weight landed at 51.7 on core 0 and at 52.1 on core 6, where the forecast had 43.5, and the eleventh at 74.1, where it had 68. On five of the eight cores (1, 2, 3, 5 and 7) TensorE waited for a weight in unit 0, by 0.3 to 2.2 us; in e1 core 0 waited 3.0. That is what the prediction had named as a sign of being wrong, and rival 2 in a small form. TensorE's waits of core 7 and its timeline on core 1:

```profile
PE ps L361 <- DMA sb_Wp<-w_in: 2.2, 1, 2.2
```

```profile
52.23 3.61 PE L361 MATMUL ps<-sb_XN,sb_Wp 128*128 128x512 bf16 x16 [1.17 <-DMA sb_Wp<-w_in]
```

The forecast counted x of unit 1 among the loads beside the weights, but not x of unit 2, which on core 0 was issued at 31.9 and landed at 49.8: the third and fourth weight landed 10.6 us apart (36.4 and 47.0), those from the fifth on 3.5 us in the mean. No run held that load back, so this cause is argued from the times. It cost so little because the products were late too: the first product of the fifth weight was due at 53.1 on core 0 and at some 51 on cores 1, 3 and 5, not at 47 to 49. Their pace, DMA view of core 6 over the first 110 us (tenths busy in 40 slices of 2.75 us):

```profile
DMA  1279999999999999999999999999996058893000
```

The engines are busy without a gap to about 83 us. The Trainium skill (DMA: Bandwidth & Descriptors, Anatomy of one DMA) gives a fit from which I had estimated 4.4 us a megabyte for one transfer. The trace has none by itself; in the stream one landed every 3.5 us. Rival 4, slow descriptors, did not occur: issuing six took 5.20 us of GpSimd in one row of its timeline.

**First window.** 61.5 forecast, 61.7 measured on six cores; but the metric is the slowest core, and squares in ScalarE's order made that 68.1. I had asked of TensorE, VectorE and SP what stands behind a new wait, not of ScalarE.

**Tail.** Forecast 0 beyond the periods; 9.2 less 2.3, 6.8 us, came in the mean of the cores. I had read SP's queue for the R copies alone, and not for the token load behind a store. The sum goes from core 0 of before to the slowest core now, core 6. There the spread of unit 2 came 23.9 us earlier and not 28.4, the first window gave nothing and not 6.2, the periods gave 32.7 and not 31.6, and the tail 5.7 more: 4.3 us less than forecast, by misses of both signs. That the total is close is in part luck.

## What to carry to other kernels

Before work is moved off an engine because another waits for it, list in the timeline what this engine does between the last input and the late output: if the moved work isn't among it, the move gains nothing, and a reordering may. In a hand-written order every instruction that waits for a transfer should stand behind those that TensorE needs next, for here the slowest of eight cores was the one whose transfer came late. Undo each part of a change that brings much: here the tables of the periods brought some 45 of 63.6 us, and the move to which I had put them down brought nothing.

## What the runs showed that I had not expected

- A core's x may land several us later than another's in one execution (x of unit 3 took 13.8 us to land on core 6 and 9.4 on core 1, and was issued 3 us later there; squares start at 131.59 and 124.24), and with squares ahead of exponentials this made one core's first window 6.4 us longer.
- GpSimd products beside VectorE lengthened VectorE's other operations by 0.4 us a period, for 8 products of 0.81 us: far less than the holds of the head's casts had suggested, where one operation of 0.23 us took 5.23 beside a 5.36 us instruction [rows 9].
- Weights issued from 12 us on, 4 us before unit 0's x had landed (16.2 on core 6), did not delay it (e8: unit 0 is spread at 24.6, with the waits at 24.7).
- In the stream of weights the fourth landed 10.6 us after the third while x of unit 2 was loaded beside it; from the fifth on they came 3.5 us apart (core 0).
